# Products of the recurrence's third and fourth channel blocks in the first slot, first tiles scaled by column halves, background results taken out at once

## What was changed

Slot 0 now computes the products and the convolution of units 1, 2 and 3 of the first 512 rows behind those of unit 0, where it had unit 1 alone; slots 2 and 3 have none left. Units 2 and 3 have buffers of their own. The table of rotations for tile 1 has a buffer of its own, loaded as soon as the first half of the first tile is normalised; before, it was loaded into the one table buffer after tile 0's rotation. The first four tiles are scaled and shifted in two halves of 512 columns, all first halves first. The square of tile 5 and its scaling move from slot 1 to slot 0. On DVE the part of the background work that empties `ps5` is split off as `dve_bg_out`: in slots 5 and later it runs ahead of the masked scores, in slots below 5 right behind them; the rest, `dve_bg`, runs behind the gate's product in all slots.

```diff
+    at(st, "xc2", [128, 512])
+    at(st + 2048, "xc3", [128, 512])
+    at(st + 4096, "gl2", [128, 512])
+    at(st + 8192 + 6144, "gl3", [128, 512])
+    at(st + 8192 + 2048, "tab1", [128, 2, 8, 64])
...
+def lbuf(i):
+
+    return i if i < 4 else i % 2
...
@@ sp_program
+    e.wait_ge(S["h0"], 1)
+    e.dma_start(out=B["tab1"][:], in_=G["c_rope"][cols(1)]).then_inc(S["d_tab1"], 16)
@@ sp_slot
-    if tau + 1 < NT:
-        e.wait_ge(S["rot"], tau + 1)
+    if 1 <= tau and tau + 1 < NT:
+        e.wait_ge(S["rot"], 1 if tau == 1 else tau + 1)
@@ pe_x
-        e.wait_ge(S["h0"], T + 1)
+        e.wait_ge(S["h0"], T + 5)
@@ pe_slot
-    if T != 1:
+    if T == 0 or T >= 4:
         pe_L1(e, B, S, F, T)
     pe_x(e, B, S, F, tau + 4)
     pe_qkT(e, B, S, F, T)
     if T == 0:
         pe_qk(e, B, S, F, 1)
-        pe_L1(e, B, S, F, 1)
+        for i in (1, 2, 3):
+            pe_L1(e, B, S, F, i)
@@ act_slot
-    if T != 1:
+    if T == 0 or T >= 4:
         act_L1(e, B, S, F, T)
...
     if T == 0:
-        act_L1(e, B, S, F, 1)
+        act_square(e, B, S, F, 5, B["h"][:])
+        for i in (1, 2, 3):
+            act_L1(e, B, S, F, i)
...
-    if tau + 5 < NT + 4:
+    if 1 <= tau and tau + 5 < NT + 4:
         act_square(e, B, S, F, tau + 5, B["h"][:])
@@ dve_program
-    for T in range(4):
-        dve_scale(e, B, S, F, T)
-        e.wait_ge(S["free3"], F.up("3", "sh", 1))
-        e.wait_ge(S["hs"], T + 1)
-        e.tensor_tensor(B["he%d" % T][:], xbuf(B, T)[:], B["sh_row"][:], ALU.add).then_inc(S["h0"], 1)
+    for half in range(2):
+        for T in range(4):
+            dve_first(e, B, S, F, T, half, c)
...
+def dve_first(e, B, S, F, T, half, c):
+
+    k, bank = cols(half, 512), "23"[half]
+    x = xbuf(B, T)
+    e.wait_ge(S["free" + bank], F.up(bank, "gs", half))
+    e.wait_ge(S["rr"], T + 1)
+    i = e.scalar_tensor_tensor(x[:, k], x[:, k], B["rstd"][:, T:T + 1], B["gs_row"][:, k], ALU.mult, ALU.mult)
+    if half == 1:
+        i.then_inc(S["hs"], 1)
+        e.wait_ge(S["hs"], T + 1)
+    else:
+        e.wait_ge(S["dve"], c(i))
+    e.tensor_tensor(B["he%d" % T][:, k], x[:, k], B["sh_row"][:, k], ALU.add).then_inc(S["h0"], 1)
@@ dve_rope
+    tab = B["tab1" if T == 1 else "tab"]
@@ dve_slot
-    dve_scale(e, B, S, F, tau + 4)
     if T != 1:
+        dve_scale(e, B, S, F, tau + 4)
         dve_rope(e, B, S, F, T)
...
-    if T != 1:
+    if T == 0 or T >= 4:
         dve_conv(e, B, S, F, T, c)
     if T == 0:
         dve_rope(e, B, S, F, 1)
         dve_conv(e, B, S, F, 1, c)
+        dve_scale(e, B, S, F, 5)
+        dve_conv(e, B, S, F, 2, c)
+        dve_conv(e, B, S, F, 3, c)
     if tau >= 1:
         dve_fin(e, B, S, F, tau - 1, c)
-    if tau in BG_EARLY:
-        dve_bg(e, B, S, F, tau, c)
+    if tau >= 5:
+        dve_bg_out(e, B, S, F, tau)
...
+    if tau < 5:
+        dve_bg_out(e, B, S, F, tau)
     sg = B["sg%d" % (T % 2)]
     e.wait_ge(S["tg"], T + 1)
     e.scalar_tensor_tensor(sg[:], sg[:], 1.0, B["ps1"][:, :], ALU.add, ALU.mult).then_inc(S["free1"], 1)
-    if tau not in BG_EARLY:
-        dve_bg(e, B, S, F, tau, c)
+    dve_bg(e, B, S, F, tau, c)
...
-def dve_bg(e, B, S, F, tau, c):
+def dve_bg_out(e, B, S, F, tau):
+
     if tau in ADA_SLOT:
         dve_ada(e, B, S, F, ADA_SLOT[tau])
...
```

More of the change, by code:

```diff
@@ L98 @@
     + ["dve", "act", "pool"]
-    + ["d_ident", "d_vfm", "d_c", "d_xs", "d_mask", "d_rot", "d_sst", "d_tab", "d_xt", "d_xe0", "d_xe1", "d_xe2", "d_xe3",
+    + ["d_ident", "d_vfm", "d_c", "d_xs", "d_mask", "d_rot", "d_sst", "d_tab", "d_tab1", "d_xt", "d_xe0", "d_xe1", "d_xe2", "d_xe3",
        "d_w0", "d_w1", "d_w2", "d_w3", "d_wri", "d_wout"] + ["d_win%d" % j for j in range(6)]
@@ L997, in act_L1 @@
     k = i % 4
-    if i >= 2:
+    if i >= 4:
         e.wait_ge(S["cat"], i - 1)
@@ L1002, in act_L1 @@
     o = VFM["clw"][0] + k * 4 + 3
-    e.activation(B["xc%d" % (i % 2)][:], B["ps2"][:, :], AF.Identity, scale=B["vfm"][:, o:o + 1],
+    e.activation(B["xc%d" % lbuf(i)][:], B["ps2"][:, :], AF.Identity, scale=B["vfm"][:, o:o + 1],
                  bias=V(B, "clb")[:, k:k + 1]).then_inc(S["xci"], 1)
     e.wait_ge(S["full3"], F.up("3", "L1", i))
-    e.activation(B["gl%d" % (i % 2)][:], B["ps3"][:, :], AF.Gelu_apprx_tanh).then_inc(S["free3"], 1)
+    e.activation(B["gl%d" % lbuf(i)][:], B["ps3"][:, :], AF.Gelu_apprx_tanh).then_inc(S["free3"], 1)
 def act_gn(e, B, S, F, T):
@@ L1221, in dve_ada @@
                     over(V(B, "b_ada")[:, 4 * hb:4 * hb + 4], 17), ALU.add).then_inc(S["free5"], 1)
+def dve_first(e, B, S, F, T, half, c):
[10 more added lines that the diff above has]
+    e.tensor_tensor(B["he%d" % T][:, k], x[:, k], B["sh_row"][:, k], ALU.add).then_inc(S["h0"], 1)
 def dve_scale(e, B, S, F, T):
-    if T == 0:
-        e.wait_ge(S["free3"], F.up("3", "gs", 1))
     if T == NT:
@@ L1236, in dve_fin @@
     s, k = divmod(i, 4)
-    u, ig, xc = B["u"], B["ig"], B["xc%d" % (i % 2)]
+    u, ig, xc = B["u"], B["ig"], B["xc%d" % lbuf(i)]
     e.wait_ge(S["sqr"], i + 1)
@@ L1254, in dve_rope @@
     e.wait_ge(S["full01"], F.up("01", "qk", T))
-    e.wait_ge(S["d_tab"], 16 * (T + 1))
+    if T == 1:
+        e.wait_ge(S["d_tab1"], 16)
+    else:
+        e.wait_ge(S["d_tab"], 16 * max(T, 1))
     if T >= 1:
@@ L1260, in dve_rope @@
     m2 = B["m2"][:, :].rearrange("p (h t d) -> p h t d", h=8, t=2)
-    cos, sin = B["tab"][:, 0], B["tab"][:, 1]
+    tab = B["tab1" if T == 1 else "tab"]
+    cos, sin = tab[:, 0], tab[:, 1]
     e.tensor_tensor(m1, v, cos.unsqueeze(2).broadcast_to([128, 8, 2, 64]), ALU.mult)
@@ L1309, in dve_conv @@
     s, k = divmod(i, 4)
-    xc = B["xc%d" % (i % 2)]
+    xc = B["xc%d" % lbuf(i)]
     e.wait_ge(S["xci"], i + 1)
@@ L1355, in dve_ret @@
     e.tensor_tensor(B["ret%d" % (t % 2)][:], B["gn"][:], B["sg%d" % (t % 2)][:], ALU.mult).then_inc(S["ret"], 1)
-BG_EARLY = (5, 6, 7, 10)
 def dve_slot(e, B, S, F, tau, c):
@@ L1395, in dve_slot @@
         dve_x1(e, B, S, F, tau - 5, 0)
-def dve_bg(e, B, S, F, tau, c):
+def dve_bg_out(e, B, S, F, tau):
     if tau in ADA_SLOT:
         dve_ada(e, B, S, F, ADA_SLOT[tau])
-    if tau == 6:
-        e.wait_ge(S["free5"], F.up("5", "ada", 9))
-        e.scalar_tensor_tensor(B["gsf"][:], B["modT"][:, 4, :, 16], 1.0, V(B, "g_ffn"), ALU.add, ALU.mult).then_inc(S["gsf"], 1)
     if tau == 1:
@@ L1406, in dve_bg @@
         e.tensor_scalar(B["s_ms"][:], B["ps5"][:, 0:NS], 1.0 / D, EPS, ALU.mult, ALU.add).then_inc(S["free5"], 1)
-    if tau == 2:
-        e.wait_ge(S["s_rs"], 1)
-        dve_s_norm(e, B, S, "xsT", 0, "g_mix", c).then_inc(S["s_h"], 1)
     if tau == 7:
@@ L1412, in dve_bg @@
         e.tensor_copy(B["s_xl"][:].rearrange("p a b -> p (a b)"), B["ps5"][:, 0:4 * NS]).then_inc(S["s_xl"], 1)
[L1413 to L1416, removed]
     if tau == 10:
@@ L1423, in dve_bg @@
         e.tensor_copy(B["s_qT"][:].rearrange("p h b -> p (h b)"), B["ps5"][:, 0:4 * NS]).then_inc(S["free5"], 1)
+def dve_bg(e, B, S, F, tau, c):
+    if tau == 6:
+        e.wait_ge(S["free5"], F.up("5", "ada", 9))
+        e.scalar_tensor_tensor(B["gsf"][:], B["modT"][:, 4, :, 16], 1.0, V(B, "g_ffn"), ALU.add, ALU.mult).then_inc(S["gsf"], 1)
+    if tau == 2:
+        e.wait_ge(S["s_rs"], 1)
+        dve_s_norm(e, B, S, "xsT", 0, "g_mix", c).then_inc(S["s_h"], 1)
+    if tau == 8:
+        dve_s_rope(e, B, S, F, c)
+    if tau == 9:
+        dve_s_conv(e, B, S, c)
+    if tau == 10:
         pr = B["s_proj"]
@@ L1784, in pool_cat @@
         e.wait_ge(S["full" + done], F.up(done, "O", 4 * (s - 2) + 3))
-    e.tensor_tensor(B["catl%d" % (s % 2)][:, k, :], B["xc%d" % (i % 2)][:], B["gl%d" % (i % 2)][:], ALU.mult).then_inc(S["cat"], 1)
+    e.tensor_tensor(B["catl%d" % (s % 2)][:, k, :], B["xc%d" % lbuf(i)][:], B["gl%d" % lbuf(i)][:], ALU.mult).then_inc(S["cat"], 1)
 def pool_acc_x1(e, G, B, S, F, T):
@@ L1810, in pool_xcb @@
         e.wait_ge(S["full6"], F.up("6", "L2", i - 1))
-    e.tensor_copy(B["xcb"][:], B["xc%d" % (i % 2)][:]).then_inc(S["xcb"], 1)
+    e.tensor_copy(B["xcb"][:], B["xc%d" % lbuf(i)][:]).then_inc(S["xcb"], 1)
     if s == NST - 1:
```

## The program it belongs to

```python
h = rmsnorm(x, g_mix) * (1.0 + scale_m) + shift_m          # scale_m, shift_m: silu(c) @ w_ada
proj = h @ w_in                                            # 1024 -> 6 x 512
q, k, v, g_ret, x_lru, g_lru = jnp.split(proj, offs, axis=-1)
qh = rotary(heads(q), pos)
kh = rotary(heads(k), pos) * (RET_HEAD_DIM ** -0.5)
o, s_ret_new = retention(qh, kh, heads(v), s_ret)          # chunks of 128 rows
...
xc, s_conv_lru_new = causal_dwconv(x_lru, s_conv_lru, conv_lru_w, conv_lru_b)   # width 4
hl, s_h_new = rg_lru(xc, s_h, pos, w_r, b_r, w_i, b_i, lam)                     # linear scan over time
lru_out = (hl * jax.nn.gelu(g_lru.astype(jnp.float32))).astype(x.dtype)
mix = jnp.concatenate([ret_out, lru_out], axis=-1) @ w_out
x = x + gate_m * mix
# then a gated ConvFFN with 2816 inner columns, and a final rmsnorm
```

## The kernel as it stood

| | before |
|---|---|
| median of 3 runs | 991.27 us (991.04 to 992.43) |
| profiled execution, own time | 992.78 us |
| span of its slowest core (core 4) | 990.9 us |
| spans of the 8 cores | 975.6 to 990.9 us |
| mean granted TensorE clock of the 8 cores | 0.928 to 0.958 |
| busy share of the span: PE, DVE, ACT, POOL | 88%, 57%, 43%, 29% |

### Profiler output for the unedited kernel

The page is one execution under the profiler, slowest core; times in us unless marked ns, Lnnn a source line. Parts: engine busy times, 40 slices in busy tenths (PEclk is TensorE's granted clock), DMA queues, the critical chain, the costliest instruction groups (busy, mean ns, idle before and its releaser), DMA issues.

```text
span 990.9 us, 16200 instructions; the slowest of 8 cores (975.6 to 990.9 us)
## 1 busy us (share of the span) xinstructions
PE 874.5 (88%) x5244; PEld 427.3 (43%) x5244; DVE 566.9 (57%) x1001; ACT 428.4 (43%) x719; POOL 284.5 (29%) x400
## 2 busy tenths in 40 slices
PE   0466978799898899999999889999999999999996
PEld 0433444345444444544445554444444444444442
DVE  0164575677989587776454532566426663366643
ACT  3125665677767474564133312343324433233310
POOL 4121543455456453453114022011231102300000
PEclk9988877799999998888888879999999999999999
DMA  8999843435554455699999953310152002330002
GB/s 209 172 184 178 178 89 85 86 86 128 112 118 99 136 164 146 172 177 149 188 244 181 167 106 75 76 43 0 26 135 77 22 1 65 85 106 23 1 23 85
DMA packets 51906, 108.94 MB, mean 110 GB/s; under 512 B 10336, under 2 KB 20208, under 8 KB 50544
## 3 DMA queue, kind: packets, MB, share of 16 engines
q0 software_dynamic: 19920, 53.22, 33.6%
q1 hardware_dynamic: 31904, 54.68, 17.4%
HBM read 124.60 MB, written 21.82 MB: 148 GB/s over the span
## 4 chain that ended last, share of the span: by engine, by line
PE 72%; DVE 13%; issue 6%; DMA 5%; ACT 2%; DVEq 1%; POOL 1%; SPq 0%; POOLq 0%; ACTq 0%
PE ps L851 16%; PE ps L823 14%; PE ps L819 13%; PE ps L584 10%; PE ps L700 6%; DMA sb_wada<-w_ada 3%; PE ps L596 2%; PE ps L776 2%; DMA sb_tab<-c_rope 1%; PE ps L562 1%; DVE sb_ac L1535 1%; DVE sb_m L1262 1%; ACT sb_ac L1112 1%; PE ps L737 1%; PE ps L576 1%
## 5 line engine op out<-in xcount | busy, mean ns | idle before, releaser
L823 PE MATMUL ps<-sb_hT,sb_wg 128*128 128x512 bf16 x704 | 171.9, 388 | 4.4 <-DVE sb_aT L1545 3.0
L819 PE MATMUL ps<-sb_hT,sb_wc 128*128 128x512 bf16 x704 | 172.4, 390 | 0.0
L1535 DVE SCALAR_TENSOR_TENSOR sb_ac<-ps,sb_vfm,sb_ac 128x511 f32<-128x511 f32 (+1 forms) x176 | 131.9, 749 | 56.1 <-ACT sb_ac L1112 39.5
L584 PE MATMUL ps<-sb_win,sb_hT 128*128 128x512 bf16 x512 | 133.2, 419 | 3.7 <-DVE sb_m L1264 2.7
L823 PEld LDWEIGHTS ps<-sb_hT,sb_wg 128*128 128x128 bf16 x704 | 65.7, 99 | 103.7 <-issue 49.9
L1111 ACT ACTIVATE sb_ucar<-ps 128x2 f32<-128x2 f32 x88 | 15.2, 172 | 214.3 <-PE ps L819 214.3
L819 PEld LDWEIGHTS ps<-sb_hT,sb_wc 128*128 128x128 bf16 x704 | 70.0, 100 | 85.7 <-issue 18.1
L851 PE MATMUL ps<-sb_wdn_hi,sb_aT 128*128 128x512 bf16 x448 | 103.0, 382 | 0.0
L1734 POOL TENSOR_TENSOR sb_h<-sb_xt,sb_sh_row 128x1024 bf16<-128x1024 f32 x28 | 68.6, 2451 | 59.1 <-DVE sb_xt L1232 44.0
L584 PEld LDWEIGHTS ps<-sb_win,sb_hT 128*128 128x128 bf16 x512 | 53.0, 106 | 75.2 <-issue 38.0
L1571 DVE TENSOR_TENSOR sb_yt<-ps,sb_gate_f 128x512 f32<-128x512 f32 x32 | 21.8, 690 | 108.1 <-PE ps L851 62.6
(11 more groups left out here) (252 smaller groups left out, 1300.4 us busy)
## 6 DMA issues: line engine op xcount, KB each, us to landing
sb_wada<-w_ada POOLq DMA_DIRECT2D x12, 1024.0 KB, 11.3
sb_tab<-c_rope SPq DMA_DIRECT2D x16, 512.0 KB, 5.9
sb_xt<-x_scr SPq DMA_DIRECT2D x16, 512.0 KB, 4.1
yp<-sb_yt SPq DMA_DIRECT2D x15, 512.0 KB, 5.0
sb_xt<-xp SPq DMA_DIRECT2D x12, 512.0 KB, 5.5
sb_win<-w_in POOLq DMA_DIRECT2D x6, 1024.0 KB, 47.8
sb_x1t<-xp POOLq DMA_DIRECT2D x12, 512.0 KB, 6.1
x_scr<-sb_x1t SPq DMA_DIRECT2D x12, 512.0 KB, 6.8
```

What stands on the lines that cost most here:

```text
L584: i = e.matmul(ps, hT[:, kc, cols(T % 4)], B["win%d" % j][:, kc, :], start=kc == 0, stop=kc == 7)
L819: i = e.matmul(B["ps" + bu][:, :], wc[:, c, kc, :], B["hT0"][:, kc, :], start=kc == 0, stop=kc == 7)
L823: i = e.matmul(B["ps" + bg][:, :], wg[:, c, kc, :], B["hT0"][:, kc, :], start=kc == 0, stop=kc == 7)
L1535: i = e.scalar_tensor_tensor(ac[:, sh:512], B["ps" + bu][:, 0:512 - sh], B["vfm"][:, o:o + 1], ac[:, sh:512], ALU.mult, ALU.add)
```

## Forecast, written ahead of the run

PE was taken to set the pace from slot 5 on, hand-offs (weight loads, then a chain through DVE) to bound the start and slots 0 to 4. Sum +4 − 5.4 − 1 − 0.5, about −3 us: 988.4 us, range 981.5 to 994.5.

## On the chip

Run time stayed within half a per cent, up by 0.5%.

The changed kernel takes 995.95 us (median of 4 runs, 995.41 to 997.46) against 991.15 us for the kernel before beside it: ratio 1.005, 95% interval 1.0032 to 1.0067. It is slower, and outside the predicted range. Executions in which one die ran at a lower granted clock, and took longer for it, are left out of all medians here.

What follows compares the result with a forecast made beforehand.

Steps and rivals of the forecast that it cites:

- Slot 0, +9 us: Slot 0: four more PE products and two convolutions start v and gate near 94 to 95 us, not 85.14; costs 9 us.
- the halved scaling would bring nothing: Start and slot 0: scaling ends some 2 us earlier, but PE only waits longer for the load that released it at 69.80 us.
- Slot 1, −5.2 us: Slot 1: gives back the 5.19 us PE waited on tile 5's shift, its scaling now being done earlier.
- Slots 2 and 3, −2.7 us each: Slots 2 and 3: DVE chain loses a convolution (some 2.5 us) and the gate's 0.68 us; 2.7 us gained each.
- this side: Slots 2 and 3 bound by ACT and PE waiting for rotation, giving back 1 us each: 994 us; slower had 0.21.
- Slot 4, −1 us: Slot 4: gains about 1 us by the order of the gate alone.
- Slots 8 and 10: Within slots 8 to 10, for which the prediction counted a gain of perhaps 0.5 us.

## Review

### Why the prediction was wrong

**The main cause.** The change moves the products and convolutions of two units of the recurrence from slots 2 and 3 into slot 0. With this alone undone, the kernel took 980.71 us (0.9885 of the kernel before, 0.9856 to 0.9915), where the whole change took 995.95 (1.005, 1.0032 to 1.0067). The move lengthens slot 0 by 13.5 us (57.17 against 43.67 us from the last load of the modulation weights) and shortens nothing behind it: slot 2 takes 21.90 us without its unit and 21.96 with it, slot 3 27.23 without and 25.74 with it. In slot 2 the unit's products ran on PE where PE, without them, waits for 0.99 and 1.98 us, and cost no time; in slot 0 they lie on the chain, one behind the other, each waiting for the convolution ahead of it.

**Slot 0, +9 us: right in cause and nearly in size.** The end of the wait for the rotation table and the row of rotation, two more product pairs and convolutions were worked out as a start of the v and gate products 9 us later, near 94 to 95 us; the terms as listed add up to 95.4 us, and core 4 started them at 95.86. Slot 0 became 9.9 us longer. That the halved scaling would bring nothing, as PE then waits for a weight load anyway, was right in its outcome: that load landed 2.1 us later behind the modulation weights (28.43 instead of 26.33 us), and 1.7 us of this went away when the early load of the table was left out. But the halving did not bring PE's work forward, as the prediction had it. DVE was done 1.6 us earlier (13.4 instead of 15.0 us after the last load of the modulation weights), while PE's first transposition, which now waits for the second half of its tile, began 1.6 us later (9.27 instead of 7.66 us) and the last 0.9 us later (16.10 instead of 15.24).

**Slot 1, −5.2 us: right in cause, too large.** PE no longer waits for the shift of tile 5. The slot became 3.65 us shorter, not 5.2: on core 4 PE then stood for 3.24 us until ACT had done its group norm, behind a row of gates, decay and copies that ACT ran without a gap, two table loads in it.

**Slots 2 and 3, −2.7 us each: the step that failed.** The prediction took the chain of waits through DVE, saw the convolution's 2.5 us and the gate's 0.68 us leave it, and allowed a little for PE close behind. The slots kept their length (21.86 and 21.90 us, 27.61 and 27.23). The time missed by 7.6 us (988.4 predicted, 995.95 measured), and these two slots are 5.0 of them. A second chain was nearly as long: from DVE's statistics over three small operations on POOL to ACT, down its group norm, copies and functions, to the copy that frees the PSUM bank for the next slot. The trace before has its room in one number: ACT sat idle for 2.98 us ahead of that last copy in slot 2. The 2.7 us would just have fitted into this; what the prediction put at nothing is that the change makes this second chain longer, by about as much. The gelu of the unit had loaded ACT's function table early; without it the 1.28 us load stands ahead of the tanh, on the chain. The convolution had kept DVE busy with an operand from PSUM while POOL did its small operations in 0.20 and 0.19 us; now DVE's scan operations on SBUF run at that time, and they take 0.71 and 1.09 us. Together this is 1.28 + 0.51 + 0.90 = 2.7 us, which by this estimate leaves 0.3 us of the 2.98. With the table loaded early the two slots became 2.8 us shorter in sum; with POOL's operations kept clear of DVE's as well, 7.5 us (slot 2 from 21.90 to 19.86 us, slot 3 from 27.23 to 21.81), of which some 3.9 us in slot 3 (read on core 6) came from TensorE running its products at the higher clock level. The clock does not explain why the slots kept their length: the cores with a granted clock of 0.81 in slot 2 took 21.8 to 21.9 us before and 21.9 to 22.0 after, and in slot 3, at 0.75 to 0.77, 27.6 to 27.7 before and 26.9 to 27.3 after.

The prediction had named this side: slots 2 and 3 bound by ACT and by PE waiting for the rotation, 1 us given back by each, 994 us. By its own terms 1 us each makes 991.8 us; 994 is the time with nothing given back, and that is what the slots did (0.4 us in sum). The ACT part of it held. PE's wait for the rotation did not end the slots, as they became shorter when the chain over POOL and ACT did.

The Trainium skill, in "ScalarE: Activation LUTs", section "What ACT_TABLE_LOAD costs", gives about 1283 ns for the load, the same for every table, and a drain of about 1380 ns on top. The trace agrees on the load (1.28 us) and shows no drain behind it: the load that starts at 133.18 us is followed by the tanh at 134.47 us, and the copy ahead of it had ended at 133.16.

**Slot 4, −1 us: too large, and covered by the clock.** The median fell by 2.8 us (25.16 to 22.35 us), but this is two things. Before, three cores had a granted clock of 0.85 in slot 4 and took 23.0 us, five had 0.77 and took 25.1 to 25.2; in the changed kernel all eight had 0.86 and took 22.3 to 22.4. With the two units moved back and the new order on DVE kept, cores at 0.78 took 24.6 to 24.7. So the order, which takes the background result out of its bank ahead of the gate's product, goes with some 0.6 us at either clock; the other 2.2 us are the clock, which the prediction had not counted: luck. Slots 8 and 10, where the order on DVE was turned too, moved by −1.4 us and +1.4 us (19.39 to 18.00, 19.29 to 20.72), in sum nothing.

**What stays open.** Slots 0 to 10 account for some 3.4 us of the loss. Slots 11 to 15 and the first part of the FFN are 1.9 and 1.8 us longer in the median, in stretches whose length differs by several us between the cores of one execution (slots 11 to 15: 127.1 to 134.5 us in the kernel before, 126.4 to 130.1 after). With the two units moved back they were as long (129.95 and 128.21 us), which speaks against that move as their cause. No run here tells whether they belong to the change.

### What to carry to other kernels

Work on an engine that would wait in that place anyway is free; moved to a stage that this engine's chain bounds, it is paid in full. Before you count a gain from shortening one chain, look for the idle time ahead of the next operation that joins it on every other engine (here 2.98 us on ACT): this is the most that you can win. Then ask whether the change makes that other chain longer, which here used up the room. Work that is taken away may have done something for its neighbours: here it loaded a function table early (1.28 us), and kept DVE off operations that held up POOL's (1.4 us).

### What the runs showed of the hardware

In slot 2 of the changed kernel two small operations of POOL on SBUF ended with the DVE operation on SBUF that ran beside them. POOL's 1.09 us operation ran from 129.02 to 130.11 us, and DVE's scan from 128.90 to 130.12; the one before it ended at 128.85 us, with DVE's product (128.10 to 128.79). Beside DVE's convolution, which reads one operand from PSUM, or with DVE waiting, the same operations took 0.19 to 0.20 us. The DVE lines:

```profile
128.10 0.69 DVE L1271 TENSOR_TENSOR sb_ig<-sb_ig,sb_u 128x512 f32<-128x512 f32 x1
128.90 1.22 DVE L1275 TENSOR_TENSOR_SCAN sb_xc<-sb_aa,sb_ig 128x512 f32<-128x512 f32 x1
```

and the POOL lines beside them:

```profile
128.14 0.71 POOL L1838 TENSOR_TENSOR sb_mr<-sb_mv,sb_rs 128x4 f32<-128x4 f32 x1
129.02 1.09 POOL L1840 TENSOR_SCALAR sb_nb<-sb_mr 128x4 f32<-128x4 f32 x1 [0.17 <-POOL sb_mr L1838]
```

The Trainium skill, in "GPSIMD Engine Reference", section "Specifications", says that GpSimd shares its SBUF interfaces with VectorE, with contention from VectorE instructions that have two SBUF inputs. The trace agrees, both operations of DVE having two (0.71 and 1.09 us against 0.20).
